# Four gate rows spread over the partitions through DRAM in a two-layer encoder on eight cores

### What is the reference?

```python
def rms_norm(x, g):
    xf = x.astype(jnp.float32)
    y = xf * lax.rsqrt(jnp.mean(xf * xf, axis=-1, keepdims=True) + RMS_EPS)
    return (y * g.astype(jnp.float32)).astype(x.dtype)
...
def reference(x, c, ada_w, ada_b, norm_gains, conv_w_in, conv_w, conv_w_out,
              attn_w_qkv, attn_rel_bias, attn_w_out, ffn_w_gate_up, ffn_w_down):
    c_act = jax.nn.silu(c)
    for i in range(DEPTH):
        mod = c_act @ ada_w[i] + ada_b[i]
        sh_m, sc_m, g_m, sh_f, sc_f, g_f = jnp.split(mod, N_ADA, axis=-1)
        h = modulate(rms_norm(x, norm_gains[i, 0]), sh_m, sc_m)
        j = i // N_MIXERS
        if i % N_MIXERS == 0:
            h = short_conv_mixer(h, conv_w_in[j], conv_w[j], conv_w_out[j])
        else:
            h = chunked_rel_attention(h, attn_w_qkv[j], attn_rel_bias[j], attn_w_out[j])
        x = x + g_m[:, None, :] * rms_norm(h, norm_gains[i, 1])
        h = modulate(rms_norm(x, norm_gains[i, 2]), sh_f, sc_f)
        h = swiglu(h, ffn_w_gate_up[i], ffn_w_down[i])
        x = x + g_f[:, None, :] * rms_norm(h, norm_gains[i, 3])
    return x
```

### What was edited?

The G items stay in the order but TensorE and VectorE do nothing for them. After the last conditioning product of a gate, SyncE stores `gcol` of this gate (128 partitions x 8 numbers) to a DRAM row of 4 KB. At the place of the G item it waits for the store and for the last reader of the old row, and issues a load that reads the 4 KB row once for each of the 128 partitions. The host permutes the gate's conditioning weights, biases and gains, so that the store leaves the channels in order. The f32 identity matrix is gone.

```diff
     return KC, 384 if name[0] == "cin" else 512
+
+
+def by_row(gate):
+
+    return gate.reshape(-1, 128, KC).transpose(0, 2, 1).reshape(-1, D)
 
...
         self.out = nc.dram_tensor("out", [N_OUT, D], F32, kind="ExternalOutput").ap()
+        self.grow = self.dram("grow", [4, 128, KC])
         self.x1 = self.dram("x1", [N_TOK, D])
...
         self.gcol = sb("gcol", [128, 4, KC], F32)
-        self.identf = sb("identf", [128, 128], F32)
         self.stats = sb("stats", [128, 160], F32)
...
         self.gcol_done = c("gcol_done")
-        self.G_done = c("G_done")
-        self.identf_done = c("identf_done")
+        self.G_row = c("G_row", 16)
+        self.G_in = c("G_in", 16)
         self.carry_done = c("carry_done")
...
             return [(self.col_done if key[2] % 3 else self.ab_done, key)]
-        if kind == "G":
-            return [(self.G_done, key)]
         if kind == "c":
...
 
-        def gates(item, main):
-
-            g = item[1]
-            w.wait_ge(self.identf_done, "ident")
-            w.wait_ge(self.gcol_done, ("ada", g // 2, 3 * (g % 2) + 2, PARTS[g // 2] - 1))
-            for n in range(2):
-                bank = bank_of(item + (n,), main)
-                for c in range(4):
-                    ins = e.matmul(ps[:, bank, c * 128:(c + 1) * 128], lhsT=self.gcol[:, g, 4 * n + c:4 * n + c + 1].to_broadcast([128, 128]),
-                                   rhs=self.identf[:], start=True, stop=True)
-                ins.then_inc(mm.sem, mm.add(item + (n,)))
-
         def pre(item):
...
                 ada(item, EARLY_ADA if item[1:3] < (0, 2) else main)
-            elif kind == "G":
-                gates(item, main)
             elif kind == "pre":
...
 
-        def gates(item):
-            g = item[1]
-            if 0 < g < 3:
-                w.wait_ge(self.tres_done, ((("conv", "ffn0")[g - 1], N_TILES - 1), 1, NB - 1))
-            elif g == 3:
-                w.wait_ge(mm, ("m2", ("ffn0", RESIDENT - 1), 1, NB - 1))
-            for n in range(2):
-                w.wait_ge(mm, item + (n,))
-                e.tensor_copy(out=gate_rows((KINDS[g],))[:, n * 512:(n + 1) * 512], in_=ps[:, bank[item + (n,)], :]).then_inc(
-                    self.G_done.sem, self.G_done.add(item + (n,)))
-
         def gate_rows(st):
...
             w.wait_ge(self.h_sq, key[1:])
-            w.wait_ge(self.G_done, ("G", KINDS.index(st[0]), 1))
+            w.wait_ge(self.G_in, KINDS.index(st[0]))
             if streamed(st) and n == 0:
...
         w.wait_ge(self.consts, "all")
-        e.tensor_copy(out=self.identf[:], in_=self.ident[:]).then_inc(self.identf_done.sem, self.identf_done.add("ident"))
         w.wait_ge(self.c_tanh, "c")
...
                     pre(("pre",))
-            elif kind == "G":
-                gates(item)
             elif kind == "tr" and by_vector(item[1], item[2]):
...
 
+        def store_gate(g):
+            w.wait_ge(self.gcol_done, ("ada", g // 2, 3 * (g % 2) + 2, PARTS[g // 2] - 1))
+            e.dma_start(out=self.grow[g], in_=self.gcol[:, g, :]).then_inc(self.G_row.sem, self.G_row.add(g))
+
+        def load_gate(g):
+            w.wait_ge(self.G_row, g)
+            if 0 < g < 3:
+                w.wait_ge(self.tres_done, ((("conv", "ffn0")[g - 1], N_TILES - 1), 1, NB - 1))
+            elif g == 3:
+                w.wait_ge(self.mm, ("m2", ("ffn0", RESIDENT - 1), 1, NB - 1))
+            to = self.G1 if g == 3 else self.G0
+            e.dma_start(out=to[:], in_=self.grow[g:g + 1].rearrange("g p c -> g (p c)").to_broadcast([128, D])).then_inc(self.G_in.sem, self.G_in.add(g))
+
         def store_x(key):
...
                 work.append((AT[key], 1, n, store_x, (key,)))
+        for g in range(4):
+            work.append((AT[("ada", g // 2, 3 * (g % 2) + 2, PARTS[g // 2] - 1)] + 3, 6, g, store_gate, (g,)))
+            work.append((AT[("G", g)], 6, g, load_gate, (g,)))
         for h in range(NH):
...
             n = D // PARTS[name[1]]
-            c0 = name[2] * D + name[3] * n
-            put(name, ada_w[name[1]][:, c0:c0 + n])
+            made = ada_w[name[1]][:, name[2] * D:name[2] * D + D]
+            if name[2] % 3 == 2:
+                made = by_row(made)
+            put(name, made[:, name[3] * n:name[3] * n + n])
         elif kind == "cin":
...
     small = np.zeros((128, 272), dtype=f)
-    small[:, 0:96] = ada_b.reshape(2, 48, 128).transpose(2, 0, 1).reshape(128, 96)
-    small[:, 96:160] = norm_gains.reshape(2, 4, KC, 128).transpose(3, 0, 1, 2).reshape(128, 64)
+    b6, g4 = ada_b.reshape(2, 6, D).copy(), norm_gains.copy()
+    for L in range(2):
+        for sub in range(2):
+            b6[L, 3 * sub + 2] = by_row(b6[L, 3 * sub + 2])[0]
+            g4[L, 2 * sub + 1] = by_row(g4[L, 2 * sub + 1])[0]
+    small[:, 0:96] = b6.reshape(2, 48, 128).transpose(2, 0, 1).reshape(128, 96)
+    small[:, 96:160] = g4.reshape(2, 4, KC, 128).transpose(3, 0, 1, 2).reshape(128, 64)
     small[:, 160:184] = conv_w[0].reshape(3, KC, 128).transpose(2, 1, 0).reshape(128, 24)
```

### What does the profiler show before the change?

How to read it: one execution, slowest core, us unless ns; L and a number is a source line. 1 busy time by engine, 2 the same in 40 slices (tenths; PEclk the granted TensorE clock), 3 DMA queues, 4 the chain that set the end, 5 groups by cost and what they waited for, 6 DMA issues and landing times. The chain is left out here.

```text
span 1929.5 us, 30455 instructions; the slowest of 8 cores (1914.3 to 1929.5 us)
## 1 busy us (share of the span) xinstructions
PE 1821.8 (94%) x12152; PEld 924.6 (48%) x12152; DVE 981.3 (51%) x1908; ACT 797.5 (41%) x1551; POOL 236.2 (12%) x473
## 2 busy tenths in 40 slices
PE   2999999989999999999996699999999999999998
PEld 1454444434444444444553345555455554554443
DVE  0566666533333333322773436765577547885532
ACT  3444554322222223244553243655445535544311
POOL 2002112101111010011331210000200002000100
PEclk8999999999999999999998899999999999999999
DMA  9958999956667776359899989524675347532841
GB/s 184 186 146 175 226 209 190 213 113 142 115 136 139 125 152 197 88 202 175 148 172 184 130 269 263 170 105 150 238 242 177 135 154 258 186 137 102 292 172 62
DMA packets 85489, 330.85 MB, mean 171 GB/s; under 512 B 7650, under 2 KB 7778, under 8 KB 69476
## 3 DMA queue, kind: packets, MB, share of 16 engines
q1 hardware_dynamic: 53716, 235.05, 36.1%
q0 software_dynamic: 31632, 93.85, 32.5%
HBM read 384.97 MB, written 63.44 MB: 232 GB/s over the span
## 5 line engine op out<-in xcount | busy, mean ns | idle before, releaser
L802 PE MATMUL ps<-hT,slot 128*128 128x512 bf16 x4512 | 1018.4, 380 | 7.5 <-DMA slot<-wunits 6.9
L802 PEld LDWEIGHTS ps<-hT,slot 128*128 128x128 bf16 x4512 | 426.0, 98 | 496.2 <-issue 7.2
L835 PE MATMUL ps<-slot,act 128*128 128x512 bf16 x1840 | 414.9, 380 | 27.8 <-DMA slot<-wlater 22.6
L1047 ACT ACTIVATE P<-z,stats 128x640 bf16<-128x640 f32 x256 | 211.9, 828 | 315.8 <-DVE stats L1267 251.1
L835 PEld LDWEIGHTS ps<-slot,act 128*128 128x128 bf16 x1840 | 174.5, 98 | 227.4 <-DMA slot<-wlater 23.1
L1234 DVE TENSOR_TENSOR tres<-ps,G 128x512 f32<-128x512 f32 x144 | 99.6, 692 | 301.1 <-ACT junk L1019 244.8
L1029 ACT ACTIVATE th<-ps 128x512 f32<-128x512 f32 x198 | 116.5, 589 | 295.3 <-PE ps L802 295.3
L1187 DVE SCALAR_TENSOR_TENSOR th<-th,ps 128x512 f32<-128x512 f32 x198 | 135.8, 686 | 194.3 <-ACT th L1029 193.4
L1267 DVE CUSTOM_DVE_ANT_0 z<-ps,bias 128x640 f32<-128x640 f32 x256 | 209.1, 817 | 11.6 <-PE ps L875 7.5
L1019 ACT ACTIVATE junk<-ps 128x512 bf16<-128x512 f32 x144 | 85.8, 596 | 262.5 <-PE ps L835 260.1
L1275 DVE COPY PT<-ps 128x640 bf16<-128x640 bf16 x256 | 124.6, 487 | 107.5 <-PE ps L885 107.0
(11 more groups left out here) (81 smaller groups left out, 1197.9 us busy)
## 6 DMA issues: line engine op xcount, KB each, us to landing
slot<-wbf SPq DMA_DIRECT2D x96, 1024.0 KB, 7.2
x<-x SPq DMA_DIRECT2D x139, 512.0 KB, 6.1
slot<-wunits POOLq DMA_DIRECT2D x28, 1024.0 KB, 19.4
wbf<-wlater POOLq DMA_DIRECT2D x23, 1024.0 KB, 16.3
bias<-bias_t SPq DMA_DIRECT2D x64, 320.0 KB, 5.2
slot<-wlater POOLq DMA_DIRECT2D x16, 1024.0 KB, 29.5
x<-xa SPq DMA_DIRECT2D x28, 512.0 KB, 10.1
x<-wunits POOLq DMA_DIRECT2D x24, 512.0 KB, 7.8
```

What stands on the lines that cost most here:

```text
L802: ins = e.matmul(ps[:, bank, :], lhsT=W[:, kc, c0:c0 + 128], rhs=hT[:, kc, :], start=(kc == 0), stop=(kc == KC - 1))
L835: ins = e.matmul(ps[:, bank, :], lhsT=lhsT, rhs=W[:, j - j0, :], start=(j == 0), stop=(j == last - 1))
L1047: e.activation(out=self.P[:, i % 3, :], in_=self.z[:, i % 2, :], func=AF.Exp, bias=self.st(96 + i % 3), scale=-1.0, accum_out=self.st(104 ...
```

### What were the times without the change?

| | |
|---|---|
| median of 3 runs | 1938.77 us (1935.09 to 1940.32) |
| the profiled execution | 1931.25 us, span 1929.5 us |
| TensorE matmul | 1821.8 us busy, 94% of the span |
| VectorE, ScalarE, GpSimd | 981.3 (51%), 797.5 (41%), 236.2 us (12%) |
| gate products on TensorE | 64 instructions of 272 to 328 ns |
| gate copies on VectorE | 8 instructions of 680 to 692 ns |
| moved by DMA | 330.85 MB |

### What did the forecast say?

The prediction took TensorE, busy for 94% of the span, to bound the kernel. From 1938.8 us it took 5.4 for three gates' products and, with a little for shared bandwidth, forecast 1934 us, range 1927 to 1942.

### Faster or slower?

The kernel now needs 0.87% more time.

| | before | changed |
|---|---|---|
| runs | 6 | 6 |
| median | 1939.51 us | 1956.3 us |
| ratio to before | 1 | 1.0087 (1.0070 to 1.0105) |
| profiled execution, slowest core | span 1929.5 us | span 1947.2 us |
| spans of the other cores | 1914.3 to 1928.2 us | 1937.4 to 1946.5 us |

The change is slower by 0.87%, 16.9 us of 1938.8 (13.6 to 20.4), and lies outside the range.

What follows compares the result with a forecast made beforehand.

Steps and rivals of the forecast that it cites:

- the attention gate's load: Attention gate row: first used at 1134.12 us, some 14 us after the queue can issue its load, so no consumer should wait.
- The time to land: Added 512 KB gate loads: judged by loads and stores of x of that size, which took 8.1 us in the busiest stretch.
- Under 1% of the bytes: Four added gate loads: four times 0.5 MB is under 1% of the 331 MB that the core moves.
- Three gates at 1.8 us each: TensorE at three gates without gaps around them: the gate products vanish, about 3 x 1.8 = 5.4 us off the path.
- The fourth gate brings nothing: Attention gate: removing 2.00 us of products gains nothing, since TensorE waits longer for the same output-projection weights.
- The other side named in the prediction: Output-projection weights pushed back, block-load queue waiting in first phase: 1.5 to 8 us at each, about 1946 us; slower 0.13.
- the removed VectorE copies and the added 4 KB stores: Eight VectorE copies of about 0.7 us: their going brings nothing; four 4 KB stores added, no consumer should wait.

### Why was the prediction wrong?

It said 1934 us, 1927 to 1942, slower with a chance of 0.13. The kernel took 1.0087 (1.0070 to 1.0105) of the time before, about 17 us more.

- **The main cause, and the step that failed: the attention gate's load.** The prediction held that its 512 KB would be issued about 14 us ahead of the first reader and land in 8.1 us, as loads and stores of x do. It took for granted that SyncE is free to issue it when the row's buffer is; the row that it cites shows the reader and not the queue. SyncE issues in order. Ahead of the gate load stood two loads of x, two of the bias and two of weights, and the first waited for a store of x to land, for 10 us, as it does for 13 us in the kernel before. So the gate load went out at 1138.2 us, behind 3712 KB in a full stretch, and landed 12.3 us later. VectorE, whose product with the gate row is this reader, stood for 25 us and TensorE behind it for 14.4 us; on the mean of the cores, TensorE's wait for this product rose from 3.8 to 16.1 us. With this one load put ahead of those six the wait fell to 4.6 us, and the kernel took 1.0037 (1.0002 to 1.0071) of the time before instead of 1.0087: by these two numbers, more than half of the loss is this place in the queue.
- **The time to land was too short as well.** The prediction took 8.1 us. The attention gate row took 10.4 to 12.3 us on the eight cores in the changed kernel, and 12.6 to 16.1 us with its load issued early. From the end of the stores ahead of it to the first reader were 13.6 us in the kernel before, so even a free queue would have left little margin or none.
- **"Under 1% of the bytes" was no bound on the harm.** The load of the first feed-forward gate, 0.5 MB, ran while the DMA engines were full (a share of 1.00 or more between 360 and 390 us) and TensorE was about to wait for conditioning weights at about 402 us. That wait rose from 5.4 to 13.1 us on the mean of the cores. With the attention load early it was 11.7 us, with both loads moved 7.3 us at a ratio of 1.0003 (0.9991 to 1.0016), and with the attention load early and this gate's bytes read twice 16.0 us.
- **Three gates at 1.8 us each: right where it was read, too much at the end.** At the three places the products and their 1.8 us are gone from TensorE's rows (the third, which was taken to cost the same, ran from 360.34 to 362.13 us). But after the first two TensorE waits for that weight block, and part is given back. A kernel with no gate products and no gate traffic, its gates constants, was 4.3 us faster than before (1.6 to 6.8), with the wait for that block at 8.0 us against 5.4. The time is too coarse to say how much of the 5.4 us survives; the waits say 2.6 us less.
- **The fourth gate brings nothing: right.** In the kernel with constants for gates, TensorE's idle time ahead of and among the first matmuls of the attention output projection was 4.7 us on the mean of the cores against 2.8 before: the 1.8 us of the products are given back there.
- **The other side named in the prediction was near, not right.** It put the harm in output-projection weights that are pushed back and in new waits in the first phase, 1.5 to 8 us at each of two places, and called that about 1946 us; on the prediction's own 1933.4 these terms give 1936 to 1949. The weights were hardly later: TensorE's idle time there was 3.6 us in the changed kernel against 2.8. SyncE's wait for the gate columns ahead of the stores was 1.2 us in all on the slowest core. What came late was the gate row, held back by waits that SyncE had before the change too.

That the removed VectorE copies and the added 4 KB stores count for nothing was not measured by itself.

The sum, by the times: 16.9 us of loss are about 9.7 us for the attention load's place (2.2 to 17.2) and 6.6 us for the feed-forward load's (0.5 us the other way to 13.7); what is left, 0.6 us, can't be told from nothing. The split is loose: without the one run at 1952.7 us among the seven with the attention load early it would be 12.4 and 3.9 us. The sum, by the traces, in means over the cores: 12.3 us more wait for the gated product, 7.7 for the conditioning block, 0.8 ahead of the output projection and 2.8 for slower matmuls in it (below), less 4 x 1.8 us of products, is 16.4 us.

With both loads moved the ratio is 1.0003 (0.9991 to 1.0016), so no gain was seen on the slowest core, while the kernel with constants for gates gained 4.3 us. What takes the difference, with the wait at about 402 us no longer than in that kernel, stays open.

The clock made the stall dearer. Ahead of it, between 1137 and 1151 us, with TensorE nearly idle, and in the 12 us after:

```profile
1130.00:1137.00 7.00, 5.41 (x24) 2.20 (x24) 0.00 (x0) 1.37 (x4) 0.72 (x2) 1.00 0.57 225
1137.00:1151.00 14.00, 0.10 (x1) 0.00 (x0) 0.25 (x1) 0.69 (x2) 0.16 (x1) 0.60 0.86 306
1151.00:1163.00 12.00, 11.50 (x42) 4.75 (x43) 8.17 (x13) 5.83 (x14) 4.02 (x8) 0.76 0.22 89
```

The columns are the stretch, its length, busy time of TensorE's matmuls, weight loads, VectorE, ScalarE and GpSimd, then the granted clock, the DMA share and GB/s. The mean clock was 0.60 and 0.76, so part of each stretch ran at the lower of the levels of 1.2 and 2.4 GHz: it was 0.50 between 1144 and 1154 us, with no matmul in the first 7 of these, and 1.00 between 1157 and 1163 us. The 40 matmuls behind the stall took 11.38 us, 284 ns each; with the load early, 39 took 8.81 us, 226 ns each. But there the 24 ahead of them took 7.07 us against 5.52, since the clock had fallen in the wait before the projection. Over all 64 matmuls and the eight cores the mean is 15.3 us before, 18.1 us in the changed kernel and 16.1 us with the load early, so the stall cost 2 to 3 us more by the clock. The Trainium skill, in "TensorE: Matmul & The Clock Gate", section "What's actually happening", calls the throttled state the default, which activity releases; by these rows the trace agrees.

### What carries over to other kernels?

Before a transfer is added to a queue that issues in order, find the transfers ahead of it and what each waits for; its issue time is theirs, not the time at which its own data are ready. Put a load that stands alone before its reader ahead of any that waits for a store to land. Price its bytes by the stretch in which they move and by who waits there, not by their share of the whole, and count a saving on an engine only up to the next wait for data that comes no sooner.

### What did the runs show of the hardware?

- A load that reads one 4 KB row for all 128 partitions (512 KB written) landed 12.3 us after its issue behind 3712 KB, next to 10.7 us for the 1024 KB weight loads issued just ahead, and 15.2 us after it where the stores of x issued just ahead took up to 13.3 us. No run here shows a cost of the repeated source by itself.
- Stores of x of 512 KB issued at 1123.3 and 1119.4 us, in full stretches, let the next load of x be issued only at 1134.6 and 1132.2 us: 11 and 13 us for a store to land, more than the median of 8.1 us of the x transfers between 1115 and 1135 us in the kernel before. A load that waits for such a store holds the queue for as long.
- 512 KB added to SyncE's queue in a stretch in which the DMA engines are full delayed a block of weights that TensorE waits for by 4.3 us on the mean of eight cores (11.7 to 16.0 us of wait), though another queue carries that block.
